# Rope queries of the fourth attention padded with zero rows to whole tiles

### Which function is being tuned?

```python
q = rope_tail(rms_norm(heads(q, D_HEADS), q_g))            # 128 + 64 elements a head
k_nope = heads(ckv @ w_uk, D_HEADS)
k_rope = broadcast(k_rope over the heads)
k = rope_tail(rms_norm(concatenate([k_nope, k_rope]), k_g))
s = einsum('bqhgd,bkhd->bhgqk', q, k) * dq ** -0.5         # dq = 192
p = softmax(s)
o = einsum('bhgqk,bkhd->bqhgd', p, v) * silu(g)
```

### Which lines change?

A tile of 128 partitions by 4 heads x 512 queries is added. GpSimd zeroes it when the last projection that reads what lies there has ended, VectorE copies each head's 64 rope rows into it, into the half of the partitions that the head has in q_rope, and the rope part of the scores multiplies all 128 rows of it with all 128 rows of the k_rope tile. The tile lies at the address of tiles 12 to 15 of out_t, which the units of this attention write after their scores.

```diff
--- before.py
+++ after.py
@@ -417,6 +417,7 @@
     MASKS = at("masks_sb", 3 * P + CTX + GRID_W, 204 * K1)
     WIN, ZERO, COLM = MASKS[:, 0:384], MASKS[:, 384:640], MASKS[:, 640:704]
     KRR = at("k_rope_raw", TOK, 204 * K1)
+    QRP = at("q_rope_padded", 4 * SEQ, 88 * K1)
     QRSQ = at("q_rope_sq", 2 * SEQ, 156 * K1)
     KR, KRSQ = at("k_rope", 2 * TOK, 0), at("k_rope_sq", TOK, 160 * K1)
     KD, VD = at("k_latent", 4 * TOK, 8 * K1), at("v_latent", 6 * 512, 20 * K1)
@@ -482,7 +483,7 @@
             "ada_mm", "ada_row", "ada_turned", "gate_mm", "gate_row", "gate_turned", "gate_taken",
             "hf_ready", "hf_hi", "h_ready", "h_odd", "half_done", "hi_done", "lo_done", "staged", "stage_used",
             "std_done", "rs_done", "xn_done", "perm_done", "cos_done", "aux_free", "rope_done", "silu_done",
-            "copied", "fp32_done", "dve_link", "pool_link",
+            "copied", "fp32_done", "pad_clear", "pad_done", "dve_link", "pool_link",
             "s_ready", "neg_ready", "p_ready", "t_ready", "pt_ready", "o_ready", "on_ready", "turned", "out_done",
             "bias_ready", "o_hi", "o_lo", "od_hi", "od_lo",
             "taken", "xg_hi", "xg_lo", "sq_ready", "sum_done", "rstd_ready", "gated", "sq_made", "sq_summed", "std_made",
@@ -1069,6 +1070,9 @@
                     if G.next is not None:
                         lo(G.next, 0)
                 side(prev)
+                if G.kind == "kn" and G.j == 0:
+                    pool.wait_ge(S["half_done"], 2 * prev.g + 2)
+                    G_.memset(QRP[:], 0.0).then_inc(S["pad_clear"], 1)
 
             step.eng = pool
 
@@ -1246,6 +1250,14 @@
                                                     in1=RS, op0=ALU.mult, op1=ALU.mult)
                     e.then_inc(S["xn_done"], 1)
 
+            def pad_queries():
+
+                dve.wait_ge(S["pad_clear"], 1)
+                for h in range(4):
+                    rows = slice(64 * (h % 2), 64 * (h % 2) + 64)
+                    Vv.tensor_copy(ktile(QRP, h, SEQ)[rows, :], ktile(QR, h // 2, SEQ)[rows, :])\
+                      .then_inc(S["pad_done"], 1)
+
             def rotate(G):
 
                 if G is None or not G.rotate:
@@ -1268,6 +1280,8 @@
                 rotate(prev2)
                 side(prev)
                 norm(prev)
+                if G.kind == "kn" and G.j == 1:
+                    pad_queries()
 
             step.eng = dve
 
@@ -1808,6 +1822,8 @@
                     pe.wait_ge(S["gate_taken"], 1)
                 vv, width = (VA, 256) if m in "ac" else (V if m == "b" else VD, 512)
                 kk = KD if m == "d" else K
+                if m == "d":
+                    pe.wait_ge(S["pad_done"], 4)
 
                 def scores(n):
                     u, h, qt = U0 + n, n // 4, n % 4
@@ -1826,9 +1842,8 @@
                         dst = ACC[:, u % 2, c:c + w]
                         e = mm(dst, q, kk[:, kv * TOK + key:kv * TOK + key + w], True, m != "d")
                         if m == "d":
-                            rows = slice(64 * (h % 2), 64 * (h % 2) + 64)
-                            e = mm(dst, ktile(QR, h // 2, SEQ)[rows, qt * P:(qt + 1) * P],
-                                   ktile(KR, h // 2, TOK)[rows, key:key + w], False, True)
+                            e = mm(dst, QRP[:, h * SEQ + qt * P:h * SEQ + (qt + 1) * P],
+                                   ktile(KR, h // 2, TOK)[:, key:key + w], False, True)
                     e.then_inc(S["s_ready"], 1)
 
                 def out_turn(n):
```

### Where does the old version spend its time?

One profiled execution on the slowest core, in us unless ns is written; L12 is line 12 of the kernel. 1 busy time (PEld: TensorE's weight loads), 2 busy tenths in 40 slices (PEclk: granted clock), 3 DMA queues, 4 the chain that ended last, 5 costly groups with the idle time before them and its releaser, 6 DMA issues.

```text
span 2963.3 us, 34277 instructions
## 1 busy us (share of the span) xinstructions
PE 2825.2 (95%) x13922; PEld 2170.9 (73%) x13922; DVE 1085.3 (37%) x1796; ACT 930.0 (31%) x1429; POOL 1104.4 (37%) x536
## 2 busy tenths in 40 slices
PE   3779999998999998899999999999999999999999
PEld 2167678877877876468887677766787877777787
DVE  2262233114224042332212458754323455666411
ACT  2032232124224222242222322255322222666411
POOL 3043302331341232015543343444455443544443
PEclk8589999999999999899999999999999999999999
DMA  7914732232237331303433233322444333232442
GB/s 291 362 38 141 236 84 57 71 91 48 57 86 109 84 86 57 123 20 112 123 107 86 71 100 85 100 79 65 143 124 118 85 86 106 73 90 72 139 125 82
DMA packets 459337, 311.94 MB, mean 105 GB/s; under 512 B 32016, under 2 KB 412816, under 8 KB 458416
## 3 DMA queue, kind: packets, MB, share of 16 engines
q1 hardware_dynamic: 425264, 265.41, 31.3%
q10 hardware_dynamic: 33920, 44.37, 5.5%
HBM read 289.71 MB, written 32.10 MB: 109 GB/s over the span
## 4 chain that ended last, share of the span: by engine, by line
PE 90%; DMA 3%; DVE 3%; POOL 2%; issue 1%; ACT 1%; SPq 0%; ACTq 0%; DVEq 0%; POOLq 0%
PE acc L1653 76%; PE aux L1653 7%; PE ssq L1656 3%; PE ssq L1653 3%; DMA ada_ring<-in_w_ada 2%; DVE x_t L1190 1%; PE aux L1656 1%; POOL normed L1041 1%; DMA raw<-in_w_in 1%; POOL w_lo L1052 1%; DMA masks_sb<-in_masks 1%; DVE rstd L1221 1%; ACT staged L726 0%; PE acc L1656 0%; DVE p L1282 0%
## 5 line engine op out<-in xcount | busy, mean ns | idle before, releaser
L1052 POOL TENSOR_TENSOR w_lo<-raw,w_hi 128x1024 fp32r<-128x1024 f32 x362 | 870.8, 2406 | 1656.7 <-ACT w_hi L747 1656.7
L1653 PE MATMUL acc<-h_hi,w_hi 128*128 128x512 f32 (+1 forms) x3232 | 1209.5, 391 | 19.2 <-DVE x_t L1190 8.0
L1653 PE MATMUL acc<-h_hi,w_lo 128*128 128x512 f32 (+1 forms) x3232 | 1172.0, 379 | 0.0
L1653 PE MATMUL acc<-h_lo,w_hi 128*128 128x512 f32 (+1 forms) x2464 | 871.3, 376 | 0.0
L747 ACT ACTIVATE w_hi<-raw 128x1024 fp32r<-128x1024 f32 x362 | 383.1, 1059 | 1156.2 <-PE acc L1653 1077.2
L1653 PEld LDWEIGHTS acc<-h_hi,w_hi 128*128 128x128 f32 x3232 | 585.0, 188 | 170.9 <-issue 48.2
L1653 PEld LDWEIGHTS acc<-h_hi,w_lo 128*128 128x128 f32 x3232 | 583.6, 188 | 117.9
L1653 PEld LDWEIGHTS acc<-h_lo,w_hi 128*128 128x128 f32 x2464 | 440.1, 188 | 93.0 <-issue 11.8
L1653 PE MATMUL acc<-out_t_lo,w_hi 128*128 128x512 f32 x768 | 298.9, 389 | 0.0
L1221 DVE RECIPROCAL rstd<-rstd 128x512 f32<-128x512 f32 (+1 forms) x29 | 118.0, 4070 | 364.4 <-ACT rstd L791 364.3
L1653 PEld LDWEIGHTS acc<-out_t_lo,w_hi 128*128 128x128 f32 x768 | 144.3, 188 | 29.1
(11 more groups left out here) (219 smaller groups left out, 2285.2 us busy)
## 6 DMA issues: line engine op xcount, KB each, us to landing
raw<-in_w_in SPq DMA_DIRECT2D x52, 1024.0 KB, 5.8
raw<-in_even_w_in SPq DMA_DIRECT2D x41, 1024.0 KB, 5.6
raw<-in_odd_w_in SPq DMA_DIRECT2D x36, 1024.0 KB, 5.6
ada_ring<-in_w_ada SPq DMA_DIRECT2D x32, 1024.0 KB, 8.7
gate_ring<-in_w_ada SPq DMA_DIRECT2D x16, 1024.0 KB, 7.0
raw<-in_w_out SPq DMA_DIRECT2D x16, 1024.0 KB, 5.9
raw<-in_even_w_out SPq DMA_DIRECT2D x16, 1024.0 KB, 5.8
raw<-in_odd_w_out SPq DMA_DIRECT2D x16, 1024.0 KB, 6.6
```

The costliest lines, as they stand in the source:

```text
L1052: G_.tensor_tensor(WL[half][:], RAW[G.rs][:, half * HALF * P:(half + 1) * HALF * P], WH[half][:].bitcast(F32), ALU.subtract).then_inc(S["l ...
L1653: return M.matmul(out_, lhsT, rhs, start=start, stop=stop, skip_group_check=True)
```

### How long did it take before?

| what | value |
|---|---|
| median of 3 runs | 2964.94 us (2964.92 to 2966.06) |
| the profiled execution's own time | 2965.12 us |
| its span | 2963.3 us |
| granted TensorE clock, mean | 0.975 |
| TensorE matmul busy | 2825.2 us (95%) |
| VectorE busy | 1085.3 us (37%) |
| ScalarE busy | 930.0 us (31%) |
| GpSimd busy | 1104.4 us (37%) |
| chain that ended last, TensorE's share | 90% |
| groups kn and vn, 1155 to 1236 us | TensorE busy 63.08 of 81.00 us, clock 0.85 |
| fourth attention, 1236 to 1326 us | TensorE busy 87.72 of 90.00 us, clock 1.00 |

### Did it help?

Run time stayed within half a per cent, down by 0.34%.

| what | before | after |
|---|---|---|
| median | 2964.92 us (7 runs) | 2954.59 us (7 runs) |
| ratio | | 0.9966, 95% interval 0.9955 to 0.9978 |
| span of the profiled execution | 2963.3 us | 2952.5 us |
| TensorE matmul busy | 2825.2 us | 2813.4 us |
| fourth attention, first score load to first load of the output projection | 89.69 us | 77.82 us |

What follows compares the result with a forecast made beforehand. The prediction took TensorE to bound the kernel where the change acts: 12.5 us from removed shape changes less 0.6 us of copies, about 11.9 us gained, giving 2953.2 us, range 2951.6 to 2956.2 us.

Steps and rivals of the forecast that it cites:

- the loss: Fourth attention's scores: four changes of shape cost TensorE 0.78 us a unit, some 0.2 us each; 16 units, 12.5 us gained.
- The mis-sized term: Fourth attention, a unit's scores: 3.36 us from first latent load to the load after the last rope score, twice 768 columns.
- slack for a unit of about 4.6 us: Fourth attention: ScalarE and VectorE have slack wide enough for a unit to last about 4.6 us.
- VectorE's four copies into the padded tile: Ahead of the latent keys' second reciprocal: 0.41 us each, about 1.65 us; VectorE idles 1.03 us, about 0.6 us reaches the path.
- The prediction's sum: Whole kernel: 12.5 us from the attention less 0.6 us of copies, about 11.9 us gained.
- the work behind the attention: Output projection behind the fourth attention: its matmuls simply start earlier.
- The strongest way to the other side: Fourth attention: extra 0.2 us belongs to same-bank accumulation, not shape; nothing saved, copies and waits stay, about 2966.5 us.

### Why was the prediction right, and where its terms were off?

The main cause of the outcome: in the fourth attention TensorE lost time at every change between matmuls of 128 and of 64 rows, four times in each of 16 units (a unit is one head and 128 queries), and the padding removes all 64 changes. The attention fell from 89.69 to 77.82 us, 11.87 us or 0.185 us a change on average. That it is the change of shape was shown by a run without padding that only issued both 128-row matmuls ahead of both 64-row ones: with half of the changes it took 83.43 us there. Giving the padded scores that order too left the attention at 77.83 us, so once all scores have 128 rows neither their order nor accumulation in one bank plays a part.

- The prediction took the loss from two places of the trace before, 3.36 us for a unit's scores and 2.58 us for as many columns in a stage with one shape, and expected all of it to go, 0.78 us a unit and 12.5 us in all. The mechanism held; the size was 0.74 us a unit and 11.87 us. The mis-sized term is the 3.36 us: it was taken from load to load, and the first of these loads ran 0.10 us ahead of its matmul where the last ran only 0.01 us ahead. From matmul to matmul the same stretch is 3.27 us, and in the changed kernel it is 2.58 us, just what the prediction took for one shape; that is 0.69 us of the 0.74. The other 0.05 us lies behind the scores: the product with the values starts 0.11 us after the small matmul ahead of it, where it was 0.16 us.
- The prediction said that ScalarE and VectorE have slack for a unit of about 4.6 us. The unit came to 4.69 us with TensorE still the bound; ScalarE still waits 2.48 us for it.
- The prediction priced VectorE's four copies into the padded tile at 1.65 us, of which 0.6 us would reach the path, since VectorE idles 1.03 us there. They took 1.77 us, and 0.70 us reached the path: from the first of two reciprocals to the second it was 7.96 us and is 8.66 us, and TensorE's wait for that chain grew from 9.29 to 9.99 us. A run with the zeroing, the copies and the waits but with the old scores showed the same 0.70 us in its trace; its time, 2966.29 us at a ratio of 1.0004 (0.9995 to 1.0013), is too coarse to show it.
- The prediction's sum had no other term, and the trace has one: TensorE's clock behind its waits in the stage that makes latent keys and values. In the profiled execution of the changed kernel the stretches behind these waits were 1.31 us shorter than before, more than the copies cost. Nothing shows this to be the change's: with the same instructions in that stage a run took 80.76 us for it where the changed kernel took 78.98 us, and a run that left it untouched took 77.80 us, against 79.59 us of before.
- The predicted 2953.2 us stands against 2954.59 us measured. With the two mis-sized terms as measured the gain would be 11.87 less 0.70, 11.2 us; the medians give 10.33 us, and the interval of the ratio (6.5 to 13.3 us) holds both. What the remaining 0.8 us is stays open; it is smaller than what one execution differs from another (the stage that makes latent keys began between 1156.70 and 1159.24 us in the five traces, and itself took 77.80 to 80.76 us).
- The prediction expected the work behind the attention only to start earlier. It did: from the attention's end to the end of the program it is 1637.32 us before and 1637.33 us after.
- The strongest way to the other side, that the loss comes of accumulating onto latent scores in the same bank, was refuted by the two runs with the other order. Its predicted time of about 2966.5 us also counts the copies in full, where the prediction's own sum lets only 0.6 us of them reach the path; by that it would be about 2965.6 us.

The Trainium skill, TensorEngine Tiling (Array Packing), section Key Properties, says that a change of the tiling mode drains TensorE. If a matmul of 64 rows counts as another mode, which no trace names, the traces agree: behind each change the load waits until the matmul in front has streamed, at 0.185 us a change between 64 and 128 rows in f32. The Trainium skill, TensorE: Matmul & The Clock Gate, section LDWEIGHTS, says that a load's time goes by its columns and not by its rows. Here too the traces agree: a load of 64 rows took 182 to 187 ns and a padded one 190 ns, both of 128 columns. The matmuls stream alike too: with the shapes issued together, loads of 64 rows behind one another came every 0.43 us, as those of the padded tile do, and the shortest record of a pass is 376 ns with 64 rows and 379 ns with 128.

### What carries over to other kernels?

Where short products of few rows alternate with whole ones in one stream of TensorE, look at the loads. Here a load that waited for no other engine and still idled until the matmul in front had streamed (0.76 us behind 512 columns, 0.33 us behind 256) marked a change of shape, and where TensorE bounds the stretch its price times the number of changes is what can be gained. Padding with zeros to all rows removed it at no cost in streaming, since a pass took as long with 64 rows as with 128 (one load every 0.43 us behind 512 columns in both). Issuing the matmuls of one shape together, without padding, got about half of it (6.26 of 11.87 us). Put the copies that padding needs where their engine idles: here 0.70 of 1.77 us lay on a chain that TensorE waits for.

The changed kernel still has such places. In the stage that makes latent keys, sums of squares of 64 rows alternate with ones of 128, and their loads idle in the same way:

```profile
1169.44 0.29 PEld L1667 LDWEIGHTS ssq<-k_rope_sq,ones_sb 64*128 64x128 f32 x2 [0.76 <-issue]
```

No run padded these, so what it would gain there is open.

### What did the runs show of the hardware?

A stage with long waits of TensorE has no single length: with the same instructions, latent keys and values took 78.98 and 78.97 us in two executions and 80.76 us in a third, and with those of before 79.59 and 77.80 us. Up to the end of the stage's first long wait they agree: 29.54 us in both without the four copies, 30.24 us in all three with them. What differs is how long the matmuls behind the waits run at the lower clock of 1.2 GHz, in which their loads are spaced 0.86 us instead of 0.43: the stretch from the first long wait's end to the second's took 34.55 us at a mean granted clock of 0.90 in the shortest and 35.97 us at 0.83 in the longest. A difference of a microsecond in such a stage is not to be put down to a change on one trace.
